# Gathered expert rows in blocks of four token quarters, summed by 32-column diagonals

**Profile.** One profiled execution on the slowest core, in us unless ns is written; L12 is line 12 of the kernel. 1 busy time (PEld: TensorE's weight loads), 2 busy tenths in 40 slices (PEclk: granted clock), 3 DMA queues, 4 the chain that ended last, 5 costly groups with the idle time before them and its releaser, 6 DMA issues.

```text
span 1861.1 us, 19442 instructions
## 1 busy us (share of the span) xinstructions
PE 1615.5 (87%) x7700; PEld 1078.6 (58%) x7700; DVE 993.2 (53%) x1843; ACT 461.4 (25%) x1018; POOL 320.3 (17%) x269
## 2 busy tenths in 40 slices
PE   7999989999897986889867666667999999899998
PEld 6857756764845544346423222226998476489963
DVE  2433334331776777258996666563566415346654
ACT  1152152230233544123333322221000013310001
POOL 0000000000112544233554545520000000000000
PEclk9999999999998998999988998898999999999999
DMA  6444221126898799999999999993544533154443
GB/s 234 174 147 176 91 91 46 53 95 224 316 407 340 311 422 398 410 423 412 413 420 421 420 422 422 421 398 141 208 158 150 209 150 131 59 204 181 165 153 113
DMA packets 55192, 471.32 MB, mean 253 GB/s; under 512 B 6592, under 2 KB 7744, under 8 KB 10432
## 3 DMA queue, kind: packets, MB, share of 16 engines
q0 software_dynamic: 36864, 268.45, 35.0%
q1 hardware_dynamic: 18240, 201.66, 28.7%
HBM read 469.04 MB, written 1.05 MB: 253 GB/s over the span
## 4 chain that ended last, share of the span: by engine, by line
PE 64%; DMA 17%; DVE 11%; ACT 4%; issue 3%; POOL 1%; SPq 0%; DVEq 0%; ACTq 0%; POOLq 0%
PE ps L2385 13%; DMA main<-in_expert_uv,main 11%; PE ps L489 7%; PE ps L445 6%; PE ps L1014 6%; PE ps L2542 5%; PE ps L415 5%; DMA panels<-in_expert_uv,main 4%; PE ps L1252 4%; PE ps L2312 3%; DVE main L942 3%; PE ps L485 2%; PE ps L2308 2%; PE ps L2331 2%; PE ps L1486 2%
## 5 line engine op out<-in xcount | busy, mean ns | idle before, releaser
L1014 PE MATMUL ps<-main 128*128 128x512 f32 x672 | 331.8, 643 | 95.9 <-ACT main L989 95.7
L924 POOL DMA_INDIRECT main<-in_expert_uv,main x206 | 250.7, 1217 | 378.1 <-PE ps L1014 215.1
L942 DVE SCALAR_TENSOR_TENSOR main<-main 128x1024 f32<-128x1024 f32 x206 | 246.9, 1222 | 98.5 <-DMA main<-in_expert_uv,main 97.3
L1014 PEld LDWEIGHTS ps<-main 128*128 128x128 f32 x672 | 131.7, 205 | 275.5 <-issue 142.1
L1014 PE MATMUL ps<-panels,main 128*128 128x512 f32 x156 | 82.4, 674 | 50.6 <-ACT main L989 39.8
L977 ACT ACTIVATE main<-main 128x2 f32<-128x2 f32 x128 | 25.9, 202 | 372.8 <-DVE main L942 293.9
L445 PE MATMUL ps<-panels,xT 128*128 128x512 f32 x256 | 112.5, 592 | 0.0
L2385 PE MATMUL ps<-main 128*128 128x128 f32 x912 | 104.9, 275 | 0.0
L2385 PEld LDWEIGHTS ps<-main 128*128 128x128 f32 x912 | 103.4, 192 | 0.0
L489 PE MATMUL ps<-panels,main 128*128 128x512 f32 x192 | 87.9, 618 | 7.3 <-ACT main L547 7.3
L1252 PEld LDWEIGHTS ps<-main 128*128 128x128 f32 x704 | 82.0, 192 | 11.9 <-issue 8.8
(11 more groups left out here) (320 smaller groups left out, 2384.8 us busy)
## 6 DMA issues: line engine op xcount, KB each, us to landing
panels<-in_wall SPq DMA_DIRECT2D x87, 2048.0 KB, 8.2
main<-in_rows SPq DMA_DIRECT2D x14, 512.0 KB, 10.1
main<-in_expert_uv,main POOLq DMA_INDIRECT x206, 17.1
main<-in_sub_keys SPq DMA_DIRECT2D x2, 1024.0 KB, 13.3
main<-in_wall SPq DMA_DIRECT2D x1, 2048.0 KB, 12.7
mats<-in_mats SPq DMA_DIRECT2D x1, 1088.0 KB, 5.5
x<-in_x SPq DMA_DIRECT2D x2, 512.0 KB, 4.0
main<-in_pool_w SPq DMA_DIRECT2D x1, 1024.0 KB, 31.6
```

The costliest lines, as they stand in the source:

```text
L924: pool.indirect_dma_start(out=self.bufs[self.buf_of[r]], out_offset=None, in_=self.c.dram["expert_uv"], in_offset=bass.IndirectOffsetOnAxi ...
L942: dve.scalar_tensor_tensor(out=u, in0=u, scalar=1.0, in1=self.c.row(m, H2), op0=ALU.mult, op1=ALU.mult, accum_out=self.dots_at[:, m, q:q + ...
L1014: mm = pe.matmul(self.c.ps[:, b, :], self.diags[self.of_pe(r) % DIAG_RING], v[:, half * HALF:(half + 1) * HALF], start=(q == 1), stop=(q = ...
```

**Starting point.**

| what | value |
|---|---|
| time, median of 3 runs | 1856.92 us (1856.31 to 1864.26) |
| span of the profiled execution (its own time) | 1861.1 us |
| PE busy | 1615.5 us (87%) |
| VectorE (DVE) busy | 993.2 us (53%) |
| ScalarE (ACT) busy | 461.4 us (25%) |
| gathers (queue q0) | 268.45 MB of 471.32 MB |

**Task.**

```python
def _peer(x, w_pq, sub_keys, expert_u, expert_v):
    ...
    gate = jax.nn.softmax(best_s.astype(jnp.float32), axis=-1).astype(x.dtype)
    ...
    def block(args):
        xt, it, gt = args                 # 128 tokens, their 128 expert numbers and gates
        u = expert_u[it]
        h = jax.nn.gelu(jnp.einsum('td,tkd->tk', xt, u), approximate=False)
        v = expert_v[it]
        return jnp.einsum('tk,tkd->td', gt * h, v)
    y = lax.map(block, (xb, ib, gb))

def first_block(...):
    ...                                   # two recurrent mixers, w_branch_a, w_branch_b, w_out
        h2 = _rmsnorm(x, norm2[l])
        x = x + _peer(h2, w_pq[l], sub_keys[l], expert_u[l], expert_v[l])
    return _rmsnorm(x, final_norm)
```

**Patch.** A gathered block now holds four slots of 32 tokens instead of one slot of 128: block `r` has token quarter `r % 4`, and partition 32k + i holds slot k of token i of that quarter. For this h2 of each quarter is repeated on four groups of 32 partitions (by a matmul and a ScalarE copy, into 4 x D more columns), and expert numbers and gates are spread by a product with a quarter mask on VectorE, a matmul with a 0/1 matrix and two copies out of PSUM. The diagonals are 128x32. Four blocks, one of each quarter, are summed together: for the left halves of v four matmuls that write PSUM partitions 0, 32, 64 and 96, then the same for the right halves. VectorE adds no rows any more. The buffers of a block are released by fours. SBUF: 38 instead of 35 tensors of D columns, a DMA scratch of 4096 bytes instead of the default 16384; three tensors of the second block move and their load waits for the dots of tile 0.

```diff
-MAIN = 35 * D
+MAIN = 38 * D
+LANES = 32
+QUARTERS = P // LANES
...
+    out = [p == i, p <= i, p > i, np.ones((P, P)), p % LANES == i % LANES]
...
-ADD_EVERY = 4
-CHOICES = ((1, 28), (92, SLOTS))
-ADDED = [r for r in range(0, 2 * SLOTS, ADD_EVERY) if not any(a <= r < b for a, b in CHOICES)]
...
-        self.diags = [c.row(0, DIAGS)[:, P * n:P * (n + 1)] for n in range(DIAG_RING)]
+        self.diags = [c.row(0, DIAGS)[:, LANES * n:LANES * (n + 1)] for n in range(DIAG_RING)]
+        self.repeated = [[c.area(D * n, D) for n in slots] for slots in REPEATED]
...
     def dot(self, dve, r):
         m, q = divmod(r, SLOTS)
         u = self.bufs[self.buf_of[r]][:, 0:D]
+        if q < QUARTERS:
+            dve.wait_ge(*self.c.un.read_out(f"choose{m}.repeat{q}"))
         dve.wait_ge(self.row_in[self.buf_of[r]], 16 * self.turn[r])
-        dve.scalar_tensor_tensor(out=u, in0=u, scalar=1.0, in1=self.c.row(m, H2), op0=ALU.mult, op1=ALU.mult,
-                                 accum_out=self.dots_at[:, m, q:q + 1]).then_inc(self.dotted, 1)
+        dve.scalar_tensor_tensor(out=u, in0=u, scalar=1.0, in1=self.repeated[m][q % QUARTERS], op0=ALU.mult,
+                                 op1=ALU.mult, accum_out=self.dots_at[:, m, q:q + 1]).then_inc(self.dotted, 1)
-
-    def add(self, dve, r):
...
-            act.activation(self.diags[self.of_pe(r) % DIAG_RING], self.c.mat("ident"), ACT.Copy,
+            act.activation(self.diags[r % DIAG_RING], self.c.mat("repeat")[:, 0:LANES], ACT.Copy,
                            scale=self.weights[:, m, q + k:q + k + 1]).then_inc(self.diag_made, 1)
 
     def sums_at(self, r):
+
         if r < PAIRED:
-            return range(r + 1 - GROUP, r + 1) if r % GROUP == GROUP - 1 else ()
-        return (r - BEHIND,) if r >= PAIRED + BEHIND else ()
+            return r + 1 - QUARTERS if r % QUARTERS == QUARTERS - 1 else None
+        return r - QUARTERS - 1 if r % QUARTERS == 1 and r > PAIRED + QUARTERS else None
...
-        pe.wait_ge(self.diag_made, self.of_pe(r) + 1)
+        pe.wait_ge(self.diag_made, first + QUARTERS)
         for half, b in enumerate(banks):
-            mm = pe.matmul(self.c.ps[:, b, :], self.diags[self.of_pe(r) % DIAG_RING],
-                           v[:, half * HALF:(half + 1) * HALF], start=(q == 1), stop=(q == SLOTS - 1))
-        mm.then_inc(self.summed, 1)
+            for k in range(QUARTERS):
+                v = self.bufs[self.buf_of[first + k]][:, D:UV]
+                at = LANES * k
+                mm = pe.matmul(self.c.ps[at:at + LANES, b, :], self.diags[(first + k) % DIAG_RING],
+                               v[:, half * HALF:(half + 1) * HALF], start=(q + k < QUARTERS),
+                               stop=(q + k >= SLOTS - QUARTERS))
+                if half == 1:
+                    mm.then_inc(self.summed, 1)
...
+    def repeat(q):
+
+        x, lanes = t.un(f"repeat{q}"), slice(LANES * q, LANES * (q + 1))
+        pe.wait_ge(*un.emptied(x))
+        for half in range(2):
+            mm = pe.matmul(un.view(x, 2)[:, half, :], c.mat("repeat")[lanes, :],
+                           t.h2[lanes, HALF * half:HALF * (half + 1)], start=True, stop=True)
+        mm.then_inc(un.filled(), 1)
+
+    def spread_out(g):
+
+        x, n = t.un(f"spread{g}"), GROUPS[g][1] * TOPK
+        pe.wait_ge(*un.emptied(x))
+        pe.wait_ge(*c.at("named_by_quarter", m, g + 1))
+        for bank, src in enumerate(t.by_quarter):
+            for k in range(QUARTERS):
+                mm = pe.matmul(un.view(x, 2)[LANES * k:LANES * (k + 1), bank, 0:n], c.mat("repeat")[:, 0:LANES],
+                               src[:, n * k:n * (k + 1)], start=True, stop=True)
+        mm.then_inc(un.filled(), 1)
...
+        act.activation(t.repeated[q], un.view(x, 2).rearrange("p b n -> p (b n)"), ACT.Copy).then_inc(un.freed(x), 1)
...
+    def by_quarter(out, x, n):
+
+        return dve.tensor_tensor(out[:, 0:QUARTERS * n * TOPK].rearrange("p (k s q) -> p k s q", k=QUARTERS, q=QUARTERS),
+                                 x.rearrange("p h (s k) -> p k (h s)", k=QUARTERS).unsqueeze(3)
+                                  .broadcast_to([P, QUARTERS, n * TOPK // QUARTERS, QUARTERS]),
+                                 t.quarter.unsqueeze(1).unsqueeze(1)
+                                  .broadcast_to([P, QUARTERS, n * TOPK // QUARTERS, QUARTERS]), ALU.mult)
...
-    part("tile0", "pq0a", "scores0", "pq0b", "scores1", "top0", "best0", "name0")
+    part("tile0", "pq0a", "scores0", "pq0b", "scores1", "repeat", "top0", "best0", "name0", "spread0")
     part("tile0", "pq1", "scores2", "top1")
     part("delta1", "gate")
     part("tile0", "best1", "name1")
-    part("tile0", "pq2", "pq3", "scores3")
+    part("tile0", "pq2", "pq3", "scores3", "spread1")
...
+    part("tile0", "spread2")
...
-    part("tile0", "top4", "best4", "name4")
+    part("tile0", "spread3", "top4", "best4", "name4", "spread4")
...
-    nc = bacc.Bacc("TRN2", target_bir_lowering=False, num_devices=1)
+    nc = bacc.Bacc("TRN2", target_bir_lowering=False, num_devices=1, dynamic_dma_scratch_size=4096)
```

More of the change, by code:

```diff
@@ L95 @@
 BESIDE[0] += [(x, q, j) for x in BOTH for q in range(2) for j in range(2)]
-MATS = (["ident", "upto", "after", "ones"]
+MATS = (["ident", "upto", "after", "ones", "repeat"]
         + [f"span{l}" for l in range(LEVELS)] + [f"level{l}" for l in range(LEVELS)])
@@ L109, in constant_matrices @@
     p, i = np.meshgrid(np.arange(P), np.arange(P), indexing="ij")
-    out = [p == i, p <= i, p > i, np.ones((P, P))]
+    out = [p == i, p <= i, p > i, np.ones((P, P)), p % LANES == i % LANES]
     spans, levels = [], []
@@ L145 @@
 H2, DIAGS = MIX_A, MIX_B
-A_LOG, IOTA, MINUS_HALF = 256, 720, 744
+REPEATED = [(35, 36, 37, H2), tuple(PARTS + n for n in (GATE_A, GATE_B, MIX_B, H2))]
+A_LOG, IOTA, QUARTER, MINUS_HALF = 256, 720, 736, 744
 ONCE = ("bt_done", "bt", "zeros", "exp_a", "z_abs", "ln", "beta", "low_diff", "q_dec", "kb", "k_dec", "q_dec_b", "k_dec_b", "low", "lam_sums", "lam_exp")
@@ L153 @@
 PER_TILE = {"neg_top": 2, "squares": 2, "norm_root": 2, "unit_rows": 2, "N_l": LEVELS, "both": 2 * LEVELS, "sum_read": 2, "p": 2 * HEADS,
-            "best_less_max": 5, "gate_exp": 5, "experts_named": 5, "gates_made": 5, "down_product": DOWN_PRODUCTS}
+            "best_less_max": 5, "gate_exp": 5, "named_by_quarter": 5, "experts_named": 5, "gates_made": 5, "down_product": DOWN_PRODUCTS}
 class Signal:
@@ L670, in project_sync @@
                      (c.small[:, A_LOG + 8:A_LOG + 16], c.dram["dt_bias"]),
-                     (c.small[:, IOTA:IOTA + TOPK], c.dram["iota"]),
+                     (c.small[:, IOTA:IOTA + TOPK + QUARTERS], c.dram["iota"]),
                      (c.area(LOW_0, D), c.dram["rows"][ROW["b_low0"]]),
@@ L853, in __init__ @@
         sem = lambda name: ctx.enter_context(nc.semaphore(name))
-        self.dotted, self.added, self.summed = sem("row_dotted"), sem("row_added"), sem("row_summed")
+        self.dotted, self.summed = sem("row_dotted"), sem("row_summed")
         self.gelu_made, self.weight_made, self.diag_made = sem("gelu_made"), sem("weight_made"), sem("diag_made")
@@ L891, in place @@
         self.last_in_panels = [last[n] for n in self.panel_bufs]
[L893 to L897, removed]
     def wait_used(self, eng, r):
[L901 to L904, removed]
+        eng.wait_ge(self.summed, r + 1)
     def gpsimd(self, pool):
@@ L933, in vector @@
                 self.dot(dve, r)
-            if r - BEHIND in ADDED:
-                self.add(dve, r - BEHIND)
             yield r + 1
@@ L983, in weigh @@
             r = first + k
-            if r in ADDED:
-                continue
             act.wait_ge(self.weight_made, r + 1)
-            if self.of_pe(r) >= DIAG_RING:
-                act.wait_ge(self.summed, self.of_pe(r) + 1 - DIAG_RING)
-            act.activation(self.diags[self.of_pe(r) % DIAG_RING], self.c.mat("ident"), ACT.Copy,
+            if r >= DIAG_RING:
+                act.wait_ge(self.summed, r + 1 - DIAG_RING)
+            act.activation(self.diags[r % DIAG_RING], self.c.mat("repeat")[:, 0:LANES], ACT.Copy,
                            scale=self.weights[:, m, q + k:q + k + 1]).then_inc(self.diag_made, 1)
@@ L993, in sums_at, with sum @@
         if r < PAIRED:
-            return range(r + 1 - GROUP, r + 1) if r % GROUP == GROUP - 1 else ()
-        return (r - BEHIND,) if r >= PAIRED + BEHIND else ()
+            return r + 1 - QUARTERS if r % QUARTERS == QUARTERS - 1 else None
+        return r - QUARTERS - 1 if r % QUARTERS == 1 and r > PAIRED + QUARTERS else None
     def tensor(self, pe):
         for r in range(2 * SLOTS + BEHIND):
-            for s in self.sums_at(r):
-                if s not in ADDED:
-                    self.sum(pe, s)
+            first = self.sums_at(r)
+            if first is not None:
+                self.sum(pe, first)
             yield r + 1
-    def sum(self, pe, r):
-        m, q = divmod(r, SLOTS)
```

(80 more changed lines are left out.)

**Effect.** Change in run time: +3.2%.

The changed kernel takes 1919.34 us (1913.73 to 1922.05, 4 runs) beside 1858.34 us before: ratio 1.0319, 95% interval 1.0298 to 1.034. It is 61 us slower, where 1847 us was forecast. The profiled execution has a span of 1916.1 us.

What follows compares the result with a forecast made beforehand. The prediction took the gathers' DMA as the bound from about 505 to 1257 us. It summed -11 (DMA gaps) - 3 (last sums) + 4 (later gather start) = -10 us, giving 1847 us, range 1829 to 1868.

Steps and rivals of the forecast that it cites:

- The gathers' DMA sets the end, and work saved elsewhere lies off the path: From about 505 to 1257 us the gathers' DMA bounds the kernel; most of the TensorE and VectorE savings lie off the path.
- Four matmuls of 32 columns in different column groups overlap, and the sums' work on TensorE falls to a third or less: Weighted sums on TensorE: 828 matmul records (414 us) become 1,024 of 32 columns, largely overlapping in fours, a third or less.
- Choices get some 5 us longer, the start of the gathers comes 4 us later: Around the choices: spreading adds some 1.5 us latency per group, choices get some 5 us longer; later gather start costs 4 us.
- Half of the 22 us in which the DMA is not full between 550 and 650 us comes back: Gathers waiting for buffers at 362 and 292 GB/s against 421: 22 us, plus 3.6 us in 700 to 750; about 11 back.
- Buffers freed by fours cost a little within that half: Gather buffers in the middle of the run: later release by fours is one reason to count only half, about 11 us.
- The prediction's strongest counter-case: With 8 to 10 buffers mid-run, the gather queue runs dry between releases: 2 to 4% of 750 us, about 1872; slower 0.23.
- The sums behind the last gather shrink by 3 us: Between the last gather and the next stage, the 6.75 us of sums shrink by about 3 us.

**Why the prediction was wrong.**

The main cause of the measured 61 us: spreading the expert numbers and gates over the partitions sends every group of choices from VectorE through TensorE and back. TensorE gets to a group late, behind its projections, VectorE stands until it does, and the gathers, which need the numbers, fall behind. With the spreading alone left out (the gathers and their bytes stay, though a partition then holds another slot and token) the kernel took 1879.24 instead of 1919.34 us. Taking out the repeating of h2 as well gave 8.4 us, and summing the blocks one by one instead of by fours 18.5 us more, which brought it to 1852.37 us beside 1858.03 before.

- *The gathers' DMA sets the end, and work saved elsewhere lies off the path*: right. TensorE's busy time fell by 168 us and the kernel got slower; where the DMA was full before and no experts are chosen, from 1050 us to the last gather, it is full after (421 GB/s in both).
- *Four matmuls of 32 columns in different column groups overlap, and the sums' work on TensorE falls to a third or less*: the overlap is right, the third is not. Four blocks (16 matmul records) took 1.92 us at a granted clock of 1.00, where the same number of 128-column records for four blocks had taken 7.03 us at 1.00, 3.7 times as long. The Trainium skill, TensorEngine Tiling (Array Packing), section Theoretical Speedup, gives up to 4 times for a dimension of 32 or less; the trace agrees with its 3.7. Over the whole run the sums kept TensorE busy 233.9 instead of 414.2 us, 56%: 64 fours of 1.92 us would be 123 us, but most ran at a lower granted clock (0.62 in 1050 to 1250 us). As this work is off the path there, that did not decide the outcome.
- *Choices get some 5 us longer, the start of the gathers comes 4 us later*: the first half of this step failed; the first gather starts 6.2 us later, near the forecast. The prediction added up run times (about 1.5 us for a group) and left out that each engine runs its instructions in its own order and stands until the other has come to the hand-over. The spreading's 160 matmul records keep TensorE busy 3.9 us. But VectorE stands 26.3 us in all until TensorE, busy with projections, gets to a group that is ready, and TensorE stands 56.7 us in front of five of the ten groups, which VectorE has not chosen yet. Before, no wait of TensorE was for a choice. Measured by removal, spreading and repeating cost 40 + 8 us, not 9.
- *Half of the 22 us in which the DMA is not full between 550 and 650 us comes back*: it did not. In 600 to 650 us the DMA moved 167 GB/s instead of 292. Only with spreading, repeating and fours all taken out did that stretch rise to 336 GB/s, and the kernel gained 5.7 us: that is what the rest of the change (smaller diagonals, no additions on VectorE, another layout of SBUF) is worth together.
- *Buffers freed by fours cost a little within that half*: under-sized; it is 18.5 to 21 us, with or without the spreading (1870.85 to 1852.37, and 1919.34 to 1897.89 us). The prediction's strongest counter-case, the gather queue running dry between releases by fours, put 2 to 4% of 750 us on it, 15 to 30 us, and the 18.5 to 21 us lie within that. At 2% it came to 1872 us. It names a real part of the loss and its size, but not the main cause, and the sum that gave 1847 us had no term for it beyond counting half of what could come back. Put into the kernel before, summing by fours alone cost 12 us (1868.96 us), and the profile does not show where.
- *The sums behind the last gather shrink by 3 us*: they take 3.76 us after, 6.75 us before. That is right, and too small to matter.

How the 40 us divide was not tried by a run of its own. The traces speak for VectorE's standing: with the spreading left out TensorE stood nearly as long, 155.2 us in front of the sums, where it had stood 110.2 us there and 56.7 us in front of the spreading. VectorE's 26.3 us were gone, 15.6 us of them ahead of the last choice of the first tile, and the gather that waits for this choice started 21.7 us earlier.

**What to carry to other kernels.**

When a change adds a hand-over between engines, count where each engine stands in its own order when the data is ready, not how long the added instructions run: a hand-over with 4 us of matmuls cost 40 us here, with VectorE standing 26 us behind TensorE's projections. And do not take an engine's longest wait for the loss before a run has removed it: TensorE's 56.7 us mostly moved to another line. Before speeding up an engine, ask which stretch it ends last in; here the DMA was full and a sum 3.7 times as fast had nothing to give. And look at what a batched operation does to the release of buffers: the same sums done singly kept TensorE busy 105 us longer and gave 21 us back.

**What the runs showed of the hardware.**

Where TensorE had less to do, its granted clock was lower: 0.62 in 1050 to 1250 us after the change, with TensorE busy 80 of 200 us, and 0.92 before, with 126 of 200 us, the DMA at 421 GB/s in both. Four blocks summed in the changed kernel, at each level of the clock, and four in the kernel before (last line):

```profile
543.58 1.92 PE L992 MATMUL ps<-main 128*32 128x512 f32 x16
564.70 3.64 PE L992 MATMUL ps<-main 128*32 128x512 f32 x16 [4.11 <-ACT main L963]
564.49 7.03 PE L1014 MATMUL ps<-main 128*128 128x512 f32 x16
```

The same group of 16 records took 1.92 us at the granted level 1.00 (2.4 GHz), right behind projections without a gap, and 3.64 us at 0.50 (1.2 GHz), behind 4.11 us of idle time. In this kernel that cost nothing visible where the DMA was full: with spreading and repeating left out and the fours kept, the clock was lower still (0.56), and the DMA share stayed 1.01.
